# Eight result buffers, eighteen kept x2 tiles, seventeen of them read in the last stages of phase 1, and expert casts that begin one stage later

### Which function is being tuned?

```
h = rmsnorm(x, norm1_g[l]);  proj = h @ w_in[l]          # 4352 columns
q, k, v, cb, cc, cx, g_attn, g_conv = jnp.split(proj, SPLIT_POINTS, axis=-1)
attn = windowed_gqa(q, k, v, attn_sink[l])               # |i-j| <= 128, 8 heads on 2
conv = short_gated_conv(cb, cc, cx, conv_w[l], conv_b[l])
merged = sigmoid(g_attn) * (attn @ w_attn_proj[l]) + sigmoid(g_conv) * (conv @ w_conv_proj[l])
x = x + merged @ w_out[l]                                 # called x2 below
h2 = rmsnorm(x, norm2_g[l])
x = x + hierarchical_moe(h2, ...)   # best of 4 groups, best 2 of its 8 experts, d_ff 256
```

### What does the change do?

- Casts: `expert_casts` is called with `it` and no longer `it + 1`, so it begins in iteration 0; its range becomes 9 experts for each 4 iterations (2, 2, 2, 3, 2, 2, 2, 3, ... , the last one in iteration 14).
- The input weights are split into tiles of their own (`Wk`, `Wu`, `Wq`, `Wcb`, `Wg`), laid at the start of the area in the order in which their last use comes. The matmuls are the same.
- X2G = 17 x2 tiles are laid over these weights, and are read back by SP on its queue in phase 1: seven in iteration 15, after the last q projection, two in iteration 16 after the last cb projection, and eight after the last gate projection; all stand ahead of that iteration's x2 and h2 stores.
- One more x2 tile is read in phase 2 at step 8 (X2N = 18 kept in all), and NT - X2N = 14 after the last block, in place of 10.
- YR is 8 in place of 4, with four more semaphores.
- POOL waits for the last output projection (`pe_wo`) ahead of the first weight gather, and for `dve_h` ahead of the clearing of `xb`, since these buffers moved.

```diff
-YR = 4
-X2N = 22
+YR = 8
+X2N = 18
+X2K = 7
+X2C = 9
+X2G = 17
...
-        Win = A.alloc(8 * PW).rearrange("p (k n) -> p k n", k=8)
+        Wk = A.alloc(8 * 256).rearrange("p (k n) -> p k n", k=8)
+        Wu = A.alloc(8 * 1024).rearrange("p (k n) -> p k n", k=8)
+        Wq = A.alloc(8 * 512).rearrange("p (k n) -> p k n", k=8)
+        Wcb = A.alloc(8 * 512).rearrange("p (k n) -> p k n", k=8)
+        Wg = A.alloc(8 * 2048).rearrange("p (k n) -> p k n", k=8)
...
-        x2p = [M.alloc(D, F32) for _ in range(X2N)] + [wflat[:, r * 2048:(r + 1) * 2048].bitcast(F32) for r in range(NT - X2N)]
+        x2p = x2e + [M.alloc(D, F32) for _ in range(X2N - X2G)] + [(wA if r < 9 else wB)[:, r % 9 * 2048:(r % 9 + 1) * 2048].bitcast(F32) for r in range(NT - X2N)]
...
-                for ex in range(2 * s, 2 * s + 2):
+                for ex in range(9 * s // 4, min(9 * (s + 1) // 4, NE)):
...
-                expert_casts(it + 1)
+                expert_casts(it)
...
                     e.wait_ge(sem["pe_ac"], 8 * NS)
+                    e.wait_ge(sem["dve_h"], NT)
...
             e.wait_ge(sem["dve_widx"], 1)
+            e.wait_ge(sem["pe_wo"], 4 * NS)
             weights(0)
...
+            def x2_back(i0, i1):
+
+                for i in range(i0, i1):
+                    e.wait_ge(sem["dst%d" % (i % 2)], 16 * (i // 2 + 1))
+                    e.dma_start(out=x2p[i], in_=out[i * 128:(i + 1) * 128, :]).then_inc(sem["dx2p"], 16)
+
             for it in range(-3, NS + 1):
                 p = it - 1
+                if it == NS - 1:
+                    e.wait_ge(sem["pe_q"], 2 * NS)
+                    x2_back(0, X2K)
+                if it == NS:
+                    e.wait_ge(sem["pe_cb"], 2 * NS)
+                    x2_back(X2K, X2C)
+                    e.wait_ge(sem["pe_g"], 8 * NS)
+                    x2_back(X2C, X2G)
...
-                if t % 4 == 0 and t // 4 < X2N:
-                    e.dma_start(out=x2p[t // 4], in_=out[t // 4 * 128:(t // 4 + 1) * 128, :]).then_inc(sem["dx2p"], 16)
+                i = X2G + t // 16
+                if t % 16 == 8 and i < X2N:
+                    e.dma_start(out=x2p[i], in_=out[i * 128:(i + 1) * 128, :]).then_inc(sem["dx2p"], 16)
```

More of the change, by code:

```diff
@@ L47 @@
 dw0 dw1 dw2 dw3 dw4 dw5 dxb0 dxb1 dxb2 dxb3 dxb4 dxb5
-pe_xT act_xT dve_xT pe_gu act_tg dve_hid pe_hidT act_hidT pe_y act_y dve_y dys0 dys1 dys2 dys3
+pe_xT act_xT dve_xT pe_gu act_tg dve_hid pe_hidT act_hidT pe_y act_y dve_y dys0 dys1 dys2 dys3 dys4 dys5 dys6 dys7
 dx2p dx2w dab0 dab1 dab2 dab3 dve_o dout
@@ L168, in build_nc @@
         A = Arena(arena_t, ARENA)
-        A.off = persist_end
-        Win = A.alloc(8 * PW).rearrange("p (k n) -> p k n", k=8)
+        A.off = persist_end + (persist_end & 1)
+        Wk = A.alloc(8 * 256).rearrange("p (k n) -> p k n", k=8)
[3 more added lines that the diff above has]
+        Wg = A.alloc(8 * 2048).rearrange("p (k n) -> p k n", k=8)
         Wa = A.alloc(4 * D).rearrange("p (k n) -> p k n", k=4)
@@ L173, in build_nc @@
         Wout = A.alloc(8 * D).rearrange("p (k n) -> p k n", k=8)
-        Wr = A.alloc(8 * 36).rearrange("p (k n) -> p k n", k=8)
         hT = [A.alloc(8 * T).rearrange("p (k n) -> p k n", k=8) for _ in range(2)]
         xt = [late.bitcast(F32), A.alloc(D, F32)]
-        xres = [A.alloc(D, F32) for _ in range(2)]
         g1b = A.alloc(D, F32)
-        g2b = A.alloc(D, F32)
         qkg = A.alloc(128, F32)
@@ L183, in build_nc @@
         hb = [A.alloc(D) for _ in range(2)]
-        h2flat = A.alloc(2 * D)
-        h2b = [h2flat[:, 0:D], h2flat[:, D:2 * D]]
         kz = [A.alloc(KVR * 128) for _ in range(2)]
@@ L217, in build_nc @@
         h2T = [A.alloc(8 * 128).rearrange("p (k n) -> p k n", k=8) for _ in range(2)]
+        xres = [A.alloc(D, F32) for _ in range(2)]
+        g2b = A.alloc(D, F32)
+        h2flat = A.alloc(2 * D)
+        h2b = [h2flat[:, 0:D], h2flat[:, D:2 * D]]
+        Wr = A.alloc(8 * 36).rearrange("p (k n) -> p k n", k=8)
         maskPb = A.alloc(128)
@@ L242, in build_nc @@
         M.off += M.off & 1
[L243 to L246, removed]
+        x2e = [M.alloc(D, F32) for _ in range(X2G)]
+        wA = M.alloc(3 * 6144)
         rflat = M.alloc(XR * 1024 + 3 * 1024 + YR * 2048)
+        wB = M.alloc(3 * 6144)
+        Wall = [(wA if w in (4, 5, 0) else wB)[:, o * 6144:(o + 1) * 6144] for w, o in ((0, 2), (1, 0), (2, 1), (3, 2), (4, 0), (5, 1))]
+        Wge = [Wall[w][:, 0:4096].rearrange("p (k n) -> p k n", k=8) for w in range(NCH)]
+        Wdn = [Wall[w][:, 4096:6144].rearrange("p (f n) -> p f n", f=2) for w in range(NCH)]
         xb = [rflat[:, r * 1024:(r + 1) * 1024] for r in range(XR)]
@@ L307, in kv @@
                     for k in range(8):
-                        ins = e.matmul(pk[:, j * 256:(j + 1) * 256], lhsT=hT[s % 2][:, k, j * 128:(j + 1) * 128], rhs=Win[:, k, K0:K0 + 256], start=(k == 0), stop=(k == 7))
+                        ins = e.matmul(pk[:, j * 256:(j + 1) * 256], lhsT=hT[s % 2][:, k, j * 128:(j + 1) * 128], rhs=Wk[:, k, :], start=(k == 0), stop=(k == 7))
                 ins.then_inc(sem["pe_kv"], 1)
@@ L325, in u_proj @@
                     e.wait_ge(sem["w_u"], 16)
-                for half, base in ((0, CC0), (1, CX0)):
+                for half, base in ((0, 0), (1, 512)):
                     for k in range(8):
-                        ins = e.matmul(pu[:, half * 256:(half + 1) * 256], lhsT=Win[:, k, base + c * 128:base + (c + 1) * 128], rhs=hT[s % 2][:, k, :], start=(k == 0), stop=(k == 7))
+                        ins = e.matmul(pu[:, half * 256:(half + 1) * 256], lhsT=Wu[:, k, base + c * 128:base + (c + 1) * 128], rhs=hT[s % 2][:, k, :], start=(k == 0), stop=(k == 7))
                 ins.then_inc(sem["pe_u"], 1)
@@ L338, in q_proj @@
                 for k in range(8):
-                    ins = e.matmul(pq[:, :], lhsT=hT[s % 2][:, k, j * 128:(j + 1) * 128], rhs=Win[:, k, Q0:Q0 + 512], start=(k == 0), stop=(k == 7))
+                    ins = e.matmul(pq[:, :], lhsT=hT[s % 2][:, k, j * 128:(j + 1) * 128], rhs=Wq[:, k, :], start=(k == 0), stop=(k == 7))
                 ins.then_inc(sem["pe_q"], 1)
@@ L406, in cb_proj @@
                     for k in range(8):
-                        ins = e.matmul(pc[:, (c % 2) * 256:(c % 2 + 1) * 256], lhsT=Win[:, k, CB0 + c * 128:CB0 + (c + 1) * 128], rhs=hT[s % 2][:, k, :], start=(k == 0), stop=(k == 7))
+                        ins = e.matmul(pc[:, (c % 2) * 256:(c % 2 + 1) * 256], lhsT=Wcb[:, k, c * 128:(c + 1) * 128], rhs=hT[s % 2][:, k, :], start=(k == 0), stop=(k == 7))
                 ins.then_inc(sem["pe_cb"], 1)
@@ L415, in gates @@
                     e.wait_ge(sem["w_g"], 32)
-                for half, base in ((0, GA0), (1, GC0)):
+                for half, base in ((0, 0), (1, 1024)):
                     for k in range(8):
-                        ins = e.matmul(pg[:, half * 256:(half + 1) * 256], lhsT=Win[:, k, base + m * 128:base + (m + 1) * 128], rhs=hT[s % 2][:, k, :], start=(k == 0), stop=(k == 7))
+                        ins = e.matmul(pg[:, half * 256:(half + 1) * 256], lhsT=Wg[:, k, base + m * 128:base + (m + 1) * 128], rhs=hT[s % 2][:, k, :], start=(k == 0), stop=(k == 7))
                 ins.then_inc(sem["pe_g"], 1)
@@ L1413, in scatter @@
                                              in_=tokv[:, 2 * s + j, c, :], in_offset=None).then_inc(sem["dtok%d" % (s % 2)], 16)
-            for c0, c1, nm in ((K0, CB0, "w_kv"), (CC0, GA0, "w_u"), (Q0, K0, "w_q"), (CB0, CC0, "w_cb"), (GA0, GC0, "w_g"), (GC0, PW, "w_g")):
-                e.dma_start(out=Win[:, :, c0:c1], in_=w_in[:, c0:c1].rearrange("(k p) n -> p k n", p=128)).then_inc(sem[nm], 16)
+            for dst, c0, c1, nm in ((Wk, K0, CB0, "w_kv"), (Wu, CC0, GA0, "w_u"), (Wq, Q0, K0, "w_q"), (Wcb, CB0, CC0, "w_cb"), (Wg[:, :, 0:1024], GA0, GC0, "w_g"), (Wg[:, :, 1024:2048], GC0, PW, "w_g")):
+                e.dma_start(out=dst, in_=w_in[:, c0:c1].rearrange("(k p) n -> p k n", p=128)).then_inc(sem[nm], 16)
             e.dma_start(out=Wa, in_=w_a.rearrange("(c p) n -> p c n", p=128)).then_inc(sem["w_rest"], 16)
```

### Where does the old version spend its time?

How to read it: one execution, slowest core, us unless ns; L and a number is a source line. 1 busy time by engine, 2 the same in 40 slices (tenths; PEclk the granted TensorE clock), 3 DMA queues, 4 the chain that set the end, 5 groups by cost and what they waited for, 6 DMA issues and landing times.

```text
span 1799.9 us, 34603 instructions; the slowest of 8 cores (1704.5 to 1799.9 us)
## 1 busy us (share of the span) xinstructions
PE 1282.1 (71%) x9858; PEld 851.7 (47%) x9858; DVE 841.0 (47%) x1929; ACT 662.2 (37%) x1294; POOL 699.9 (39%) x1035
## 2 busy tenths in 40 slices
PE   2689578888888988988988887357788877780000
PEld 2366456656656765765765665223334434340000
DVE  3235245554554554644545554424444444342356
ACT  1335153453544444444445343124334434340000
POOL 4333134343343433434434332444434434423344
PEclk9678789999999999989989998779989989895555
DMA  9999954494396486568458432199979889878999
GB/s 196 193 152 118 150 113 52 103 151 63 94 153 77 91 140 87 104 117 97 96 115 115 65 81 59 41 325 296 295 257 346 266 267 318 265 289 270 299 326 364
DMA packets 86597, 315.15 MB, mean 175 GB/s; under 512 B 22123, under 2 KB 25580, under 8 KB 80512
## 3 DMA queue, kind: packets, MB, share of 16 engines
q0 software_dynamic: 43328, 167.47, 46.1%
q1 hardware_dynamic: 38480, 128.70, 24.8%
q10 hardware_dynamic: 4608, 16.78, 2.3%
HBM read 389.99 MB, written 143.16 MB: 296 GB/s over the span
## 4 chain that ended last, share of the span: by engine, by line
PE 48%; DMA 17%; another core or an unknown queue 9%; DVE 9%; issue 8%; ACT 6%; POOL 2%; DVEq 1%; ACTq 0%; POOLq 0%; SPq 0%
PE ps L588 7%; DMA arena<-y_scr,arena 7%; PE ps L418 7%; PE ps L442 6%; PE ps L607 5%; PE ps L328 4%; PE ps L339 4%; PE ps L407 3%; DMA arena<-x 3%; DMA out<-arena 2%; PE ps L432 2%; PE ps L367 2%; DMA arena<-web_scr,arena 2%; DMA arena<-w_in 2%
## 5 line engine op out<-in xcount | busy, mean ns | idle before, releaser
L418 PE MATMUL ps<-arena 128*128 128x256 bf16 x2048 | 268.2, 286 | 3.7 <-DVE arena L996 3.7
L418 PEld LDWEIGHTS ps<-arena 128*128 128x128 bf16 x2048 | 207.3, 103 | 43.0 <-issue 7.2
L588 PE MATMUL ps<-arena 128*128 128x512 bf16 x768 | 217.4, 414 | 9.2 <-DMA arena<-web_scr,arena 8.0
L1463 POOL DMA_INDIRECT arena<-web_scr,arena x96 | 95.6, 995 | 212.4 <-PE ps L607 187.4
L1365 POOL TENSOR_TENSOR arena<-arena 128x256 bf16<-128x256 f32 x128 | 92.6, 725 | 218.9 <-DVE arena L996 213.1
L328 PE MATMUL ps<-arena 128*128 128x256 bf16 x1024 | 133.8, 283 | 38.9 <-issue 27.4
L748 ACT ACTIVATE arena<-ps 128x512 bf16<-128x512 f32 x128 | 76.3, 596 | 221.5 <-PE ps L418 180.5
L996 DVE SCALAR_TENSOR_TENSOR arena<-arena,ps 128x512 f32<-128x512 bf16 x128 | 87.7, 688 | 141.5 <-PE ps L432 137.5
L607 PE MATMUL ps<-arena 128*128 128x512 bf16 x384 | 107.9, 406 | 62.4 <-ACT arena L852 55.9
L711 ACT ACTIVATE arena<-ps,arena 128x512 bf16<-128x512 f32 x188 | 125.3, 687 | 27.2 <-PE ps L367 25.0
L1267 DVE SCALAR_TENSOR_TENSOR arena<-arena,ps 128x256 f32<-128x256 bf16 x96 | 40.5, 422 | 202.1 <-ACT arena L862 168.8
(11 more groups left out here) (204 smaller groups left out, 2438.7 us busy)
## 6 DMA issues: line engine op xcount, KB each, us to landing
web_scr<-we_l POOLq DMA_DIRECT2D x32, 1536.0 KB
y_scr<-arena SPq DMA_DIRECT2D x96, 512.0 KB
arena<-x SPq DMA_DIRECT2D x64, 512.0 KB, 6.3
out<-arena SPq DMA_DIRECT2D x32, 512.0 KB
arena<-out SPq DMA_DIRECT2D x32, 512.0 KB, 28.3
out<-arena ACTq DMA_DIRECT2D x32, 512.0 KB
h_scr<-arena SPq DMA_DIRECT2D x32, 256.0 KB, 6.0
arena<-w_in POOLq DMA_DIRECT2D x3, 2048.0 KB, 64.2
```

What stands on the lines that cost most here:

```text
L418: ins = e.matmul(pg[:, half * 256:(half + 1) * 256], lhsT=Win[:, k, base + m * 128:base + (m + 1) * 128], rhs=hT[s % 2][:, k, :], start=(k ...
L588: ins = e.matmul(psb[1 + t % 2][:, :], lhsT=XT[t % 3][:, k, :], rhs=Wge[w][:, k, :], start=(k == 0), stop=(k == 7))
L1463: e.indirect_dma_start(out=Wall[w], out_offset=None, in_=web_d[:, :], in_offset=bass.IndirectOffsetOnAxis(ap=widx[:, b:b + 1], axis=0), bo ...
```

### How long did it take before?

| | us |
|---|---|
| median of 3 runs (lowest to highest) | 1795.28 (1792.27 to 1829.01) |
| the profiled execution's own time | 1801.42 |
| its span (core 3, the slowest; the 8 cores 1704.5 to 1799.9) | 1799.9 |
| PE busy | 1282.1 (71%) |
| DVE / ACT / POOL busy | 841.0 / 662.2 / 699.9 |
| moved by DMA | 315.15 MB |

### What happened to the run time?

Faster: a run takes 3.4% less time than it did.

The changed kernel is faster: ratio 0.966 to the kernel before, 95% interval 0.955 to 0.976, and 0.979, 0.972 to 0.987, in a second series. On the median of before, 1795 us, these are 61 and 37 us. The forecast was 36.

The account below looks back on a forecast made before the run. It took DMA to bound the start, PE the middle, and DMA nearly phase 2 and the tail; -27 + 3 + 1 - 20 + 7 = -36 against the median 1795.3 gave 1759 us, range 1745 to 1772.

Parts of the forecast that it names:

- rival A: Whole kernel: DMA sets the pace everywhere, 42 us gained in the start and 30 in the loop, 1734 us; chance 0.25.
- Step 1: Start of phase 1: casts one stage later remove the stall of stage 1, -27 us, bounds -42 and 0.
- Step 2: Phase 1, stages 3, 7 and 11: nine casts in four stages cost +3 us, bounds 0 and +6.
- Rival D: Stages 3, 7, 11: the third cast outlasts the stage, 41 us lost in each, 1882 us; chance 0.05.
- Step 3: End of phase 1: seventeen x2 reads in the last stages cost +1 us, bounds 0 and +12.
- Step 4: Loop of phase 2: 22 reads beside the y stores become one, -20 us, ends 0 and -35.
- Rival B: Loop of phase 2: fewer bytes do not shorten it, -16 us in all, 1779 us; chance 0.11.
- Step 5: Tail: four more tiles read after the last block cost +7 us, bounds 0 and +7.
- Rival C: Stage 1: the stall stays, something other than the casts' pieces holding the store, or stores landing late; 1786 us, chance 0.11.

Follow-up runs that it names:

- Experiment 3: The changed kernel with the cast schedule of before (begun in iteration -1, two a stage); ratio 0.989 to the kernel before, stage 1 102 us.
- experiment 1: The kernel before with the new cast schedule alone (begun in iteration 0, nine in four stages); ratio 0.985 to the kernel before, stage 1 58 us.
- experiment 4: The changed kernel with each cast issued as two column halves (pieces of 6 KB); ratio 0.965 to the kernel before.
- experiment 5: The kernel before, its cast schedule kept, with each cast issued as two column halves; ratio 0.981 to the kernel before, stage 1 60 us.
- experiment 6: The changed kernel with four result buffers used in place of eight (YR = 4); ratio 0.973 to the kernel before, loop 389 us.
- experiment 7: The changed kernel with all eighteen x2 reads in the loop of phase 2, none in phase 1; ratio 0.987 to the kernel before, loop 409 us.
- experiment 9: The kernel before with 18 x2 tiles kept in place of 22 (X2N = 18); no usable interval, tail 185 us for 179.

### Why was the prediction right, and where it missed?

The sum of 36 us held by the second series (0.979 of 1795 is 1758 us, the forecast 1759) and by the mean core (33 and 39 us). The first series' ratio gives 1734 us, which is rival A's time and below my own range of 1745 to 1772. And where the sum held it was by luck in part: two errors of 13 to 20 us each, in steps 1 and 2, cancel.

**Step 1 missed in size.** I took -27 with -42 as the bound; the mean core gained 40 to 44. The term was taken from core 3 and core 2 at a clock of 0.81, and this clock did not come again in the second profile. Core 0 had the right price in the earlier trace rows, 102.8 against 60.8. Its mechanism was right as told: the loads at 172 to 174 us (I had 175 to 180), casts 0 to 3 done near 172. Experiment 3 brings the stall back, experiment 1 removes it alone, and experiments 4 and 5 show what in the casts holds the store.

**Step 2 missed, and it is the largest error.** I took +3, and nothing for the landing on core 3; stages 3 and 4 lost 20 to 23 us. The failed step is "46.9 us to the landing, plus some 6 us for the load, of 65.4. Nothing." It used one load. There are two, and the second waits for the second store, which landed ten microseconds after the first (loads at 313.28 and 323.27 on core 6); the earlier trace rows has such a second load in stage 1, 18 us behind the first. It also set the 46.9 us against core 3's stage of 65.4 us, while the stages ahead of stage 3 take 58 and 60 or 61 us on the mean of the changed kernel. Rival D named what happens then: the load meets the next casts and costs 41 us; measured 36.89 on core 6. But it happened on most cores at stages 3 and 4 and on single cores at 7 and 11, not on all three times: core 7's stages 3 and 4 took 61 us each. As a whole time D was wrong (1882 us); as a mechanism it took half of step 1's gain back.

**Step 3 held.** 57 and 56 us from the last x2 store to the first product, 58 and 57 before.

**Step 4 held.** -20, measured -19 and -20, and experiments 6 and 7 give it to the reads. Its sign, fewer waits for `web_scr`, shows on the mean core but not on core 3, which went from 8.0 to 52.4 us. Rival B (the loop doesn't follow) falls. Of rival A the 42 us at the start came; its 30 in the loop is over what came.

**Step 5 held.** +7, measured +7 and +6; experiment 9 shows 6 for the four tiles alone, with the exception of experiment 7.

**Rival C** falls with experiments 1, 4 and 5. It was also what a rule of the Trainium skill would give (DMA: Bandwidth & Descriptors, Queues, rings and completion order): an engine drains a packet of some 9 to 17 descriptors before it turns to another queue. Here the eight rows of a tile took 41.29 us, the time of about eight pieces of a cast, and 16.6 us when the pieces became smaller; 8.3 pieces of 32 KB or 16.5 of 6 KB went by for each engine meanwhile (experiment 5). So SP's rows did not go together in one turn, and the measurement decides. That queues take turns at all, which the same page of the Trainium skill says, the trace agrees with.

**The slowest core.** Sum and ratio agree better on the mean core (33 and 39 us) than on the slowest (1799.9 to 1739.7, and 1766.6 to 1731.0): 60 and 36 us. I tied the sum to core 3 of one profile; in the others cores 5, 1 and 3 were the slowest.

### What carries over to other kernels?

A background copy with large pieces costs other queues in turns, not in bytes: here a transfer of n rows for each engine waited for about n pieces of 32 KB, or 2n of 6 KB, so cut the pieces before you reschedule the copy, and count every transfer of the dependent sequence, the last one above all, against the time to the next copy. Price a stall on several cores, and take a clock or a pause of one core in one profile for an accident until a second profile has it. A wait for a buffer in the profile is not yet a gain from more buffers: here the waits went and the loop stayed, while the buffers' room would have kept four tiles worth 6 us of tail.

### What did the runs show of the hardware that was not expected?

- With pieces of 32 KB, a 512 KB store took 41 to 46 us beside a cast; with rows of 6 KB, 16.6 to 17.3 us, for some 11% more engine time for each MB cast.
- Three casts took 42 us when all cores cast together and 27 us when the neighbour was mostly not casting, with the engines 94% busy in both: busy time of a DMA engine is not work done.
- A 32 KB piece of a cast took 3.4 to 3.5 us on the mean while the other core of its pair did not cast, and 4.6 us while it did; the other six cores' casts changed it by 0.1 to 0.2 us each.
